# Expert weights streamed in twelve chunks of 1 MB instead of six of 2 MB, in a mixture-of-experts step

### What does this kernel compute?

```python
D_MODEL = D_FF = 1024; N_EXPERTS = 32; TOP_K = 4

def reference(...):
    xp = merge_branches(xp, a_out, combine_by_denominator(outs, lses), memory_attention(q_c, mem_kv), gate_logits, *merge_w)
    xp = channel_mixer(xp, *ffn_w)
    ...
    xs = channel_mixer(xs, *ffn_w)
    y_prompt, y_sample = rmsnorm(xp, norm_final), rmsnorm(xs, norm_final)

def moe_swiglu(h, w_router, b_router, w_gate_up, b_gate_up, w_down, b_down):
    ...
    def expert_block(args):      # w_gate_up (32, 1024, 2048), w_down (32, 1024, 1024)
        xb, e = args
        gate, up = jnp.split(xb @ w_gate_up[e] + b_gate_up[e], 2, axis=-1)
        gate = jnp.minimum(gate, SWIGLU_LIMIT)
        up = jnp.clip(up, -SWIGLU_LIMIT, SWIGLU_LIMIT)
        act = gate * jax.nn.sigmoid(SWIGLU_ALPHA * gate) * (up + 1.0)
        return act @ w_down[e] + b_down[e]
    ...
```

### What does the change do?

Each gate and up chunk now holds one k step (128 rows, one row of 8 KB a partition), each down chunk two (256 rows; partition p holds the rows 2p and 2p+1 of the chunk, 4 KB each, and the source is given as two rows instead of one run). There are 12 chunks and 12 slots in the same space, with 12 semaphores and 12 loads an expert. TensorE waits for a chunk at each gate and up step and at every second down step, and releases each slot as soon as it is used. The rows that a k step takes differ, so the operands of the gather are contiguous instead of every second element, and those of the turns every second instead of every fourth.

```diff
-GU, DN = 4, 2
-CHUNKS = GU + DN
-SLOT = 4 * D
+CHUNKS = KD + KD // 2
...
-            return k if k < 2 else 2 + (k - 1) % 4
+            return k if k < 4 else 4 + (k - 2) % 8
...
             def chunk_dyn(e, k):
                 s = chunk_slot(k)
-                if k < GU:
-                    src = I["w_gate_up"][0, bass.ds(e, 1), k * 2 * P:(k + 1) * 2 * P, :].rearrange("e (p j) c -> p (e j c)", p=P)
+                if k < KD:
+                    src = I["w_gate_up"][0, bass.ds(e, 1), k * P:(k + 1) * P, :].rearrange("e p c -> p (e c)")
+                    dst = chunk_view(k)
                 else:
-                    src = I["w_down"][0, bass.ds(e, 1), (k - GU) * 4 * P:(k - GU + 1) * 4 * P, :].rearrange("e (p j) c -> p (e j c)", p=P)
-                sp.dma_start(chunk_view(k), src).then_inc(s_chunk_in[s], 16)
+                    r = (k - KD) * 2 * P
+                    src = I["w_down"][0, bass.ds(e, 1), r:r + 2 * P, :].rearrange("e (p j) c -> p (e j) c", p=P)
+                    dst = chunk_view(k).rearrange("p (j c) -> p j c", j=2)
+                sp.dma_start(dst, src).then_inc(s_chunk_in[s], 16)
...
                     if k == CHUNKS - 1:
                         sp.wait_ge(s_y, n33 + 1)
-                    elif k == GU - 1:
+                    elif k == KD - 1:
                         sp.wait_ge(s_gu, n32 * 2)
-                    elif k < GU:
+                    elif k < KD:
                         sp.wait_ge(s_used, n32 * USED + (k + 1 - USED))
...
-                    first = k // 2 * 2 * P + k % 2
-                    ks, out = slice(first, first + 2 * P - 1, 2), p_x[:, k * SLOTS:(k + 1) * SLOTS]
+                    ks, out = slice(k * P, (k + 1) * P), p_x[:, k * SLOTS:(k + 1) * SLOTS]
...
-                        if k % 2 == 0:
-                            pe.wait_ge(s_chunk_in[chunk_slot(k // 2)], n32 * 16 + 16)
-                        w = chunk_view(k // 2)[:, (k % 2) * 2 * D:(k % 2 + 1) * 2 * D]
+                        pe.wait_ge(s_chunk_in[chunk_slot(k)], n32 * 16 + 16)
+                        w = chunk_view(k)
...
-                        if k % 2 == 1 and k < KD - 1:
+                        if k < KD - 1:
                             last.then_inc(s_used, 1)
...
-                            first = k // 4 * 4 * P + k % 4
-                            last = turn(p_hT[:, k, :], h_tok[:, first:first + 4 * P - 3:4], P)
+                            first = k // 2 * 2 * P + k % 2
+                            last = turn(p_hT[:, k, :], h_tok[:, first:first + 2 * P - 1:2], P)
...
-                        c = GU + k // 4
+                        c = KD + k // 2
...
-                        if k % 4 == 0:
+                        if k % 2 == 0:
                             pe.wait_ge(s_chunk_in[chunk_slot(c)], n32 * 16 + 16)
-                        w = chunk_view(c)[:, (k % 4) * D:(k % 4 + 1) * D]
+                        w = chunk_view(c)[:, (k % 2) * D:(k % 2 + 1) * D]
                         last = column_pair(p_y, actT[:, k, :], w[:, 0:512], w[:, 512:1024], k == 0, k == KD - 1)
                         if k == KD - 1:
                             last.then_inc(s_y, 1)
-                        elif k % 4 == 3:
+                        elif k % 2 == 1:
                             last.then_inc(s_used, 1)
```

More of the change, by code:

```diff
@@ L193, in sem @@
             return ctx.enter_context(nc.semaphore(name))
-        weights_at = sb("weights", [P, CHUNKS * SLOT])
-        scratch = weights_at[:, 0:2 * SLOT]
-        ring = weights_at[:, 2 * SLOT:CHUNKS * SLOT]
+        weights_at = sb("weights", [P, CHUNKS * 2048])
+        scratch = weights_at[:, 0:4 * 2048]
+        ring = weights_at[:, 4 * 2048:CHUNKS * 2048]
         def block_view(name, p=P):
@@ L206, in chunk_slot @@
         def chunk_slot(k):
-            return k if k < 2 else 2 + (k - 1) % 4
+            return k if k < 4 else 4 + (k - 2) % 8
         def chunk_view(k):
             n = chunk_slot(k)
-            return weights_at[:, n * SLOT:(n + 1) * SLOT]
+            return weights_at[:, n * 2048:(n + 1) * 2048]
         kv_b = [scratch[:, n * 1792:n * 1792 + 768].rearrange("p (g c) -> p g c", g=NG) for n in range(2)]
@@ L428, in chunk @@
                 s = chunk_slot(k)
-                if k < GU:
-                    src = I["w_gate_up"][0, e, k * 2 * P:(k + 1) * 2 * P, :].rearrange("(p j) c -> p (j c)", p=P)
-                else:
-                    src = I["w_down"][0, e, (k - GU) * 4 * P:(k - GU + 1) * 4 * P, :].rearrange("(p j) c -> p (j c)", p=P)
-                sp.dma_start(chunk_view(k), src).then_inc(s_chunk_in[s], 16)
+                if k < KD:
+                    src = I["w_gate_up"][0, e, k * P:(k + 1) * P, :]
+                    dst = chunk_view(k)
+                else:
+                    r = (k - KD) * 2 * P
+                    src = I["w_down"][0, e, r:r + 2 * P, :].rearrange("(p j) c -> p j c", p=P)
+                    dst = chunk_view(k).rearrange("p (j c) -> p j c", j=2)
+                sp.dma_start(dst, src).then_inc(s_chunk_in[s], 16)
             def chunk_dyn(e, k):
                 s = chunk_slot(k)
-                if k < GU:
-                    src = I["w_gate_up"][0, bass.ds(e, 1), k * 2 * P:(k + 1) * 2 * P, :].rearrange("e (p j) c -> p (e j c)", p=P)
-                else:
-                    src = I["w_down"][0, bass.ds(e, 1), (k - GU) * 4 * P:(k - GU + 1) * 4 * P, :].rearrange("e (p j) c -> p (e j c)", p=P)
-                sp.dma_start(chunk_view(k), src).then_inc(s_chunk_in[s], 16)
+                if k < KD:
+                    src = I["w_gate_up"][0, bass.ds(e, 1), k * P:(k + 1) * P, :].rearrange("e p c -> p (e c)")
+                    dst = chunk_view(k)
+                else:
+                    r = (k - KD) * 2 * P
+                    src = I["w_down"][0, bass.ds(e, 1), r:r + 2 * P, :].rearrange("e (p j) c -> p (e j) c", p=P)
+                    dst = chunk_view(k).rearrange("p (j c) -> p j c", j=2)
+                sp.dma_start(dst, src).then_inc(s_chunk_in[s], 16)
             for k in range(CHUNKS):
-                if k < 2:
+                if k < 4:
                     sp.wait_ge(s_mixed, 2 * (CH + HPG))
@@ L448, in _ @@
                 else:
-                    sp.wait_ge(s_job, last_job[{3: 17, 4: 18, 5: 19, 2: 20}[chunk_slot(k)]])
+                    sp.wait_ge(s_job, last_job[{6: 17, 8: 18, 10: 19, 4: 20}[chunk_slot(k) // 2 * 2]])
                 chunk(0, k)
```

### Where does the old version spend its time?

The page is one execution under the profiler, slowest core; times in us unless marked ns, Lnnn a source line. Parts: engine busy times, 40 slices in busy tenths (PEclk is TensorE's granted clock), DMA queues, the critical chain, the costliest instruction groups (busy, mean ns, idle before and its releaser), DMA issues.

```text
span 1433.1 us, 18992 instructions
## 1 busy us (share of the span) xinstructions
PE 1337.5 (93%) x7723; PEld 638.1 (45%) x7723; DVE 374.0 (26%) x836; ACT 246.9 (17%) x400; POOL 60.6 (4%) x101
## 2 busy tenths in 40 slices
PE   6999968997899699999999999999999999999995
PEld 5666447655674343334334333333334333343333
DVE  3001685220312521222222222221222122221223
ACT  2010112220202211111112111111112111111112
POOL 2022121120000000000000000000000000000000
PEclk9999989998999899999999999999999999999998
DMA  9998375377883599999999999999999999999992
GB/s 340 368 358 316 136 255 195 117 256 250 322 331 138 209 406 428 430 427 429 429 428 429 427 430 427 429 428 429 429 427 430 427 429 427 429 429 428 430 427 98
DMA packets 56938, 515.11 MB, mean 359 GB/s; under 512 B 5379, under 2 KB 6491, under 8 KB 31536
## 3 DMA queue, kind: packets, MB, share of 16 engines
q1 hardware_dynamic: 50000, 493.68, 83.8%
q0 software_dynamic: 6576, 20.25, 4.4%
q10 hardware_dynamic: 336, 0.82, 0.2%
HBM read 511.21 MB, written 47.52 MB: 390 GB/s over the span
## 4 chain that ended last, share of the span: by engine, by line
PE 56%; DMA 34%; DVE 5%; issue 2%; ACT 1%; POOL 1%; SPq 0%; DVEq 0%; ACTq 0%; POOLq 0%
PE psum L567 54%; DMA weights<-in_w_gate_up 33%; PE psum L570 3%; DMA weights<-in_w_mem_kv 1%; DMA weights<-in_cache_mem_kv 1%; DVE qk L1355 1%; DVE weights L1061 0%; POOL weights L512 0%; DVE pair L1203 0%; DVE weights L1057 0%; DVE samp L1059 0%; DVE samp L1065 0%; ACT th L1503 0%; DVE x L1380 0%; DVE kvt L1249 0%
## 5 line engine op out<-in xcount | busy, mean ns | idle before, releaser
L567 PE MATMUL psum<-weights,wsp 128*64 128x512 f32 x2048 | 487.5, 602 | 12.6 <-DMA weights<-in_w_gate_up 11.3
L567 PE MATMUL psum<-weights,merged 128*64 128x512 f32 (+2 forms) x1152 | 272.8, 595 | 1.5 <-issue 1.5
L567 PEld LDWEIGHTS psum<-weights,wsp 128*64 128x64 f32 x2048 | 129.2, 136 | 255.8 <-issue 202.7
L1325 DVE TENSOR_TENSOR hT<-psum,hT 128x264 f32<-128x264 f32 x264 | 101.8, 428 | 523.5 <-PE psum L567 523.4
L567 PE MATMUL psum<-hT,weights 128*128 128x264 f32 x704 | 170.0, 400 | 7.1 <-DVE pair L1203 6.7
L567 PEld LDWEIGHTS psum<-weights,merged 128*64 128x64 f32 (+2 forms) x1152 | 89.6, 140 | 156.3 <-issue 154.6
L567 PEld LDWEIGHTS psum<-hT,weights 128*128 128x128 f32 x704 | 137.1, 197 | 35.7 <-DVE pair L1203 10.4
L567 PE MATMUL psum<-bT,merged 64*128 64x264 f32 x528 | 94.2, 434 | 1.1 <-ACT merged L1580 0.7
L1561 ACT COPY bT<-psum 128x264 f32<-128x264 f32 x33 | 12.5, 378 | 476.7 <-PE psum L570 476.7
L1355 DVE TENSOR_SCALAR qk<-psum,lowest 128x512 f32<-128x512 f32 x64 | 48.1, 751 | 158.2 <-PE psum L567 154.8
L567 PEld LDWEIGHTS psum<-bT,merged 64*128 64x128 f32 x528 | 39.8, 184 | 106.7 <-issue 103.8
(11 more groups left out here) (264 smaller groups left out, 702.1 us busy)
## 6 DMA issues: line engine op xcount, KB each, us to landing
weights<-in_w_gate_up SPq DMA_DIRECT2D x128, 2048.0 KB, 24.6
weights<-in_w_down SPq DMA_DIRECT2D x64, 2048.0 KB, 22.9
out<-in_cache_win_kv SPq DMA_DIRECT2D x8, 4094.0 KB, 22.1
weights<-in_w_in SPq DMA_DIRECT2D x13, 2048.0 KB, 11.5
out<-in_cache_win_kv SPq DMA_DIRECT2D x2, 4088.0 KB, 19.7
weights<-in_cache_mem_kv POOLq DMA_DIRECT2D x14, 512.0 KB, 6.1
weights<-in_cache_win_kv POOLq DMA_DIRECT2D x42, 128.0 KB, 4.0
weights<-in_w_mem_kv SPq DMA_DIRECT2D x2, 2048.0 KB, 17.7
```

What stands on the lines that cost most here:

```text
L567: return nc.tensor.matmul(out, lhsT, rhs, start=start, stop=stop, **kw)
L1325: V.tensor_tensor(acc[:, c, :], p_a[j % 2][part], acc[:, c, :], ALU.add).then_inc(s_acc, 1)
```

### How long did it take before?

| | |
|---|---|
| time, median of 3 | 1434.82 us (1433.76 to 1434.93) |
| profiled execution, its own time | 1434.93 us |
| its span in the profile | 1433.1 us |
| TensorE (PE) busy | 1337.5 us, 93% of the span |
| granted TensorE clock | 0.976 of full speed |
| VectorE, ScalarE, GpSimd busy | 374.0, 246.9, 60.6 us |
| SP queue | 50,000 packets, 493.68 MB, 83.8% of sixteen engines' span |
| chain that ended last | PE 56%, DMA 34%, VectorE 5% |
| gate and up loads | 128 of 2048 KB, median 24.6 us from issue to landing |
| down loads | 64 of 2048 KB, median 22.9 us |

### What did the forecast say?

The sixteen DMA engines were taken as the limit from about 540 us on. From 1434.8 us, plus 10 for smaller packets, minus 5 for finer grain, it forecast 1440 us, between 1430 and 1453.

### Faster or slower?

Run time went up by 0.61%.

The changed kernel took 1443.16 us (median of 4 runs, 1442.34 to 1443.64) where the kernel before took 1434.88 us beside it: ratio 1.0061, 95% interval 1.0045 to 1.0077, slower by about 8 us. The profiled execution took 1440.91 us, the shortest of the changed kernel's runs, with a span of 1439.1 us and a granted clock of 0.977 (0.976 before).

What follows compares the result with a forecast made beforehand.

Steps and rivals of the forecast that it cites:

- The limit: From about 540 us on, sixteen DMA engines limit: 29.37 us for an expert's 12.6 MB, against TensorE's 28.31 us.
- The cost of the smaller packets: Weight stream: halving packets to 8 KB adds one 7 ns fixed cost per 16 KB, 1.1%, 10 us over 32 experts.
- The finer grain: First slot free 2.5 us earlier, and TensorE following the stream's end about 2.5 us closer; 5 us off for both.
- 4 KB packets for the down weights: If the w_down source isn't merged into 8 KB runs, its 4 KB packets add 7 us more.
- Twice as many semaphore packets: Weight loads: the doubled semaphore packets may add a little; no size given.
- The contiguous operands: Operands of gathers and turns lie on TensorE, which isn't the limit, so they give nothing.
- The strongest way to the other side: Early fixed cost was contention with the other queue; 8 KB runs like 16 KB, finer grain's 5 us stands: 1430 us; faster 0.17.

Runs made afterwards that it cites:

- Finer waits alone: Changed kernel's twelve 8 KB-packet loads, TensorE waiting load by load, but slots released and refilled by twos as in the kernel before; 1443.76 us, ratio 1.0076.
- finer releases alone: Changed kernel with TensorE waiting for two loads at a time, each slot still released and refilled by itself; 1445.54 us, ratio 1.0095.

### Why the prediction had the direction right and the size of one term wrong

The main cause, shown: the change halves the packets of the weight stream from 16 KB to 8 KB, each packet has a fixed cost of about 9.5 ns on its DMA engine, and the DMA engines are what the expert loop waits for. With smaller packets alone, the loads, slots, waits and releases left as they were, the expert loop grew from 929.9 to 944.4 us, by 14.4 us, and the stream fell from 429 to 422 GB/s. The finer waits and releases of the change gave some 5 to 6 us back, so the loop of the changed kernel took 938.3 us and the kernel 1443.16 us instead of 1434.88 us. In a second set of runs it took 1443.94 us against 1433.72 us. The forecast was 1440 us, 5 us slower: the right mechanism, with the loss taken too small.

- **The limit was named rightly.** The forecast said that the sixteen DMA engines limit the loop, at 29.37 us an expert against 28.31 us of TensorE. After the change TensorE's undisturbed expert still takes 28.32 us and the period late in the loop is 29.82 us, with the engines' busy share at 1.01 in both.

- **The cost of the smaller packets was the step mis-sized.** It was forecast as 7 ns a packet and 10 us in sum, and measured as 14.4 us. The 7 ns came from a line through two stretches of the kernel before, one with packets of 16 KB at 430 GB/s and one early stretch of 8 us, with packets of 2,563 B on average at 406 GB/s, in which a second queue was also moving data (packets, MB, busy share):

```profile
q1 hardware_dynamic: 955, 1.93, 63.3%
q0 software_dynamic: 353, 1.31, 40.8%
```

The straight line is sensitive to that rate: with 396 GB/s in place of 406 it would give 9.6 ns, an estimate. With the stream alone the period of an expert was 29.37 us with packets of 16 KB, 29.83 us with 8 KB and 30.71 us with 4 KB. That is 0.46 us for 48 more packets on each engine (12.58 MB over 16 engines is 48 packets of 16 KB or 96 of 8 KB) and 1.34 us for 144 more: 9.6 and 9.3 ns. The sum is then 31 experts of 0.46 us, 14.3 us (the first expert's loads land ahead of the loop; the forecast had counted 32). Why the early mixed stretch gives a lower cost was not tried.

The Trainium skill, "DMA: Bandwidth & Descriptors", section "Why small descriptors are slow (HBM only)", describes a fixed overhead of about 3 cycles for each packet. At the 850 MHz that its section "Where 436 GB/s comes from" gives for the fabric, that is 3.5 ns, an estimate from the page. These runs agree that there is a fixed cost for each packet and show it between 4 and 16 KB, but it is larger, 9.3 to 9.6 ns in all; the measurement decides.

- **The finer grain was sized about rightly, by parts that differ a little.** The forecast took off 5 us, half for a start of the stream 2.5 us earlier and half for an end that follows it 2.5 us closer. With the changed kernel's loads, but TensorE waiting for and releasing two at a time, the loop took 943.95 us, against 938.3 and 939.3 us in two profiles of the changed kernel: 4.7 to 5.7 us. The start came 1.7 us earlier and not 2.5 us: SP issues the first refill 6.0 us after the loop's start instead of 7.8 us. The 2.5 us were read from two later k steps with a scatter of 0.7 us between them. Between the first two k steps there is none, and before the change they run as one piece of 3.65 us for both:

```profile
484.07 3.65 PE L567 MATMUL psum<-weights,wsp 128*64 128x512 f32 x16 [0.17 <-ACT wsp L1557]
```

The end followed about 2.5 us closer, as forecast: TensorE's last down product ended 5.1 to 5.6 us after the DMA fell silent in the kernels with coarse waits and 2.8 to 3.0 us after it in those with fine ones. That makes 4.2 us; the rest, 0.5 to 1.5 us, lies in the stream between and is not clear of the 1.0 us by which two profiles of the changed kernel differ there. Finer waits alone and finer releases alone each gave 3.1 us of loop.

- **Two further costs that the forecast named didn't come.** 4 KB packets for the down weights would have added 7 us by its sum; the trace has 30,906 packets of 8,192 B and none of 4 KB, so the two adjacent rows were moved as one run. Twice as many semaphore packets cost nothing: with the coarse grain, twelve loads of 8 KB packets had a period of 29.81 us and a loop of 944.0 us, and six loads 29.83 us and 944.4 us. The Trainium skill, "DMA: Bandwidth & Descriptors", section "Anatomy of one DMA — SWDGE (gpsimd) path", calls the semaphore write essentially free; these loads are issued by SP, and for them the runs agree.

- **The contiguous operands gave nothing, as forecast.** The 56 gather matmuls of an expert take 1.83 us before and after, and an expert that waits for nothing 28.31 us before and 28.32 us after.

- **The strongest way to the other side** was that the early estimate was contention and 8 KB packets run as fast as 16 KB ones. The kernel with 8 KB packets alone, at 1.0093 (1.0075 to 1.0111) of the time before, rules that out. In sum, 14.4 - 5.7 = 8.7 us by the loops, against 8.35 us between the loops before and after and 8.3 us of time. The forecast's two terms, 10 and 5 us, were both smaller than measured (14.4 and 4.7 to 5.7 us). What part of the miss cancelled in the sum cancelled by luck.

### What carries over to other kernels?

Where a loop waits for a saturated stream, count the packets: the size of the contiguous run that each partition gets sets the rate even at 8 and 16 KB, and here half the run cost 1.6% of the stream. A finer grain of waits and releases is worth its ends once, a few microseconds at the start of the stream and at its end, while a packet cost is paid in every iteration, so the longer the stream the more the packet weighs. Take the cost of a packet from stretches in which one queue runs alone, with packets of one size each: from a mixed stretch of 8 us it came out a quarter too small here.

### What did the runs show that had not been expected?

SP's issue of a load grew long although the DMA engines lost nothing by it. Late in the loop of the changed kernel an issue takes 1.9 us in the median, and before 0.33 us (minimum, median and maximum in ns):

```profile
L445 SPq DMA_DIRECT2D weights<-in_w_gate_up x184: 327/1919/3372, 711.1 to 1378.4; - x184
```

```profile
L441 SPq DMA_DIRECT2D weights<-in_w_gate_up x93: 332/333/333, 700.7 to 1370.6; - x93
```

With packets of 4 KB they took 4.7 us, and with the changed kernel's loads but coarse grain 0.33 us, where a load landed 23.4 us after its issue instead of 26.2 us. That fits an issue that is held while much is already queued, but what exactly fills up was not tried, and it isn't the bytes alone: by an estimate from the time to landing the changed kernel has 26.2 us x 422 GB/s = 11 MB under way, the kernel with six loads of 8 KB packets 25.2 x 422 = 10.6 MB and issues in 0.37 us, and the one with 4 KB packets, with the longest issues, 23.5 x 410 = 9.6 MB. It cost no time, as the period is 29.81 us with short issues and 29.82 us with long ones.

The chain's shares mislead here. In the changed kernel the chain that ended last gives DMA 20% and PE 64%, and before it gave DMA 34% and PE 56%, although the stream had become the tighter limit. The kernel with 4 KB packets, the one most bound by the stream, gives it 3%. The changed kernel first, then the one with 4 KB packets:

```profile
PE 64%; DMA 20%; DVE 6%; SPq 5%; issue 2%; ACT 1%; POOL 1%; DVEq 0%; ACTq 0%; POOLq 0%
...
SPq 50%; PE 37%; DVE 5%; DMA 3%; issue 3%; ACT 1%; POOL 0%; DVEq 0%; ACTq 0%
```

The chain passes through TensorE and SP's held issues on its way from one landing to the next. A finer grain isn't needed for that: the kernel with 4 KB packets waits and releases as coarsely as the kernel before, and its issues are the longest. With finer waits alone or finer releases alone DMA keeps 39% and 38%. The period and the busy share of the engines told the limit; the chain's shares did not.
